# Products by halves of the tokens around two norms, on one Trainium2 core

**Trace summary.** How to read it: one execution, slowest core, us unless ns; L and a number is a source line. 1 busy time by engine, 2 the same in 40 slices (tenths; PEclk the granted TensorE clock), 3 DMA queues, 4 the chain that set the end, 5 groups by cost and what they waited for, 6 DMA issues and landing times.

```text
span 3146.1 us, 36003 instructions
## 1 busy us (share of the span) xinstructions
PE 2919.3 (93%) x14605; PEld 2358.0 (75%) x14628; DVE 1547.9 (49%) x1751; ACT 618.8 (20%) x970; POOL 1147.4 (36%) x529
## 2 busy tenths in 40 slices
PE   3999999499999999869989998999989999999997
PEld 3788888488888888656878576777778888888886
DVE  7753231733333333554999734666345333333337
ACT  3101121301111100123111464544112001111101
POOL 4533324644444444372433103100234444444441
PEclk6999999699999999877999998999999999999998
DMA  7341102011111111130222100000421111111111
GB/s 284 123 145 41 41 27 101 7 54 48 47 47 47 47 47 50 37 107 21 61 74 94 39 1 1 2 2 1 152 96 47 44 50 47 47 47 47 47 49 65
DMA packets 209036, 183.17 MB, mean 58 GB/s; under 512 B 19627, under 2 KB 194234, under 8 KB 208410
## 3 DMA queue, kind: packets, MB, share of 16 engines
q1 hardware_dynamic: 206618, 173.20, 17.6%
q10 hardware_dynamic: 2304, 8.39, 0.7%
HBM read 159.68 MB, written 20.97 MB: 57 GB/s over the span
## 4 chain that ended last, share of the span: by engine, by line
PE 78%; DVE 15%; POOL 2%; ACT 2%; issue 1%; DMA 1%; SPq 0%; DVEq 0%; POOLq 0%; ACTq 0%
PE PS L978 22%; PE PS L988 21%; PE PS L796 15%; DVE MB L1848 6%; PE PS L1140 4%; PE PS L1184 3%; PE PS L782 3%; PE PS L1090 2%; PE PS L1114 2%; POOL ACC L697 2%; DVE SQ L1616 1%; PE PS L1023 1%; DVE MSUM L1572 1%; POOL L L705 1%; PE PS L1106 1%
## 5 line engine op out<-in xcount | busy, mean ns | idle before, releaser
L668 POOL TENSOR_TENSOR WHI<-RAW,ZERO 128x1024 fp32r<-128x1024 f32 x208 | 397.4, 1911 | 1600.1 <-PE PS L796 523.8
L670 POOL TENSOR_TENSOR WLO<-RAW,WHI 128x1024 fp32r<-128x1024 f32 x208 | 573.0, 2755 | 16.4
L796 PE MATMUL PS<-H,WHI 128*128 128x512 f32 x1088 | 339.2, 393 | 9.4 <-DVE L L1526 7.9
L796 PE MATMUL PS<-L,WHI 128*128 128x512 f32 x1088 | 336.6, 391 | 0.0
L796 PE MATMUL PS<-H,WLO 128*128 128x512 f32 x1088 | 335.8, 390 | 0.0
L1770 DVE TENSOR_TENSOR FT<-RL 128x1024 f32<-128x1024 f32 x64 | 120.9, 1889 | 424.4 <-ACT RL L1339 424.4
L1339 ACT ACTIVATE RL<-PS 128x1024 f32<-128x1024 f32 x64 | 65.7, 1027 | 1181.1 <-PE PS L978 1173.5
L796 PEld LDWEIGHTS PS<-H,WHI 128*128 128x128 f32 x1088 | 203.6, 189 | 52.2 <-issue 9.1
L796 PEld LDWEIGHTS PS<-L,WHI 128*128 128x128 f32 x1088 | 205.1, 188 | 43.2
L796 PEld LDWEIGHTS PS<-H,WLO 128*128 128x128 f32 x1088 | 205.0, 188 | 43.1
L1973 DVE TENSOR_REDUCE NMX<-PS 128x1 f32<-128x128 f32 (+26 forms) x128 | 93.2, 728 | 191.0 <-PE PS L1093 123.0
(11 more groups left out here) (292 smaller groups left out, 5118.1 us busy)
## 6 DMA issues: line engine op xcount, KB each, us to landing
RAW<-w_fc SPq DMA_DIRECT2D x64, 512.0 KB, 3.7
RAW<-w_ff SPq DMA_DIRECT2D x64, 512.0 KB, 3.8
RAW<-w_in SPq DMA_DIRECT2D x54, 512.0 KB, 3.8
ADA<-w_ada SPq DMA_DIRECT2D x32, 512.0 KB, 5.1
x_scratch<-X SPq DMA_DIRECT2D x2, 4096.0 KB, 13.8
RAW<-w_out SPq DMA_DIRECT2D x16, 512.0 KB, 3.8
X<-x_scratch SPq DMA_DIRECT2D x2, 4096.0 KB, 14.5
gate_scratch<-GST ACTq DMA_DIRECT2D x16, 512.0 KB, 2.7
```

The source lines that it names most:

```text
L668: nc.gpsimd.tensor_add(WHI[j][:, 0:n], RAW[j][:, 0:n], ZERO[:, 0:1].to_broadcast([P, n])).then_inc(s_whi, 1)
L670: nc.gpsimd.tensor_sub(WLO[j][:, 0:n], RAW[j][:, 0:n], WHI[j][:, 0:n].bitcast(F32)).then_inc(s_w, 1)
L796: last = mm(bank(b + t), wt[:, k, :], a[:, k * S + t * HALF:k * S + (t + 1) * HALF], start=(k == 0 and n == 0), stop=(k == KC - 1 and n == 2))
```

**Old kernel.**

- median of 3 runs: 3149.35 us
- profiled execution: 3147.88 us, span 3146.1 us
- PE busy: 2919.3 us (93%)
- DVE busy: 1547.9 us (49%)
- ACT busy: 618.8 us (20%)
- POOL busy: 1147.4 us (36%)
- chain that ended last: PE 78%, DVE 15%, POOL 2%, ACT 2%

**Reference program.**

```python
def first_block(x, c, ...):
    mod = silu(c) @ w_ada + b_ada                      # 1024 -> 6 * 1024
    shift1, scale1, gate1, shift2, scale2, gate2 = split(mod, 6)
    h = rms_norm(x, g_pre_mix) * (1 + scale1) + shift1
    ... = split(h @ w_in)                              # 1024 -> 3584
    mix = concat([y_conv, y_ret]) @ w_out              # 1024 -> 1024
    x = x + gate1 * rms_norm(mix, g_post_mix)          # first mid norm
    h = rms_norm(x, g_pre_mlp) * (1 + scale2) + shift2
    f = square(relu(h @ w_fc1)) @ w_fc2                # 1024 -> 4096 -> 1024
    return x + gate2 * rms_norm(f, g_post_mlp)         # second mid norm

def second_block(x, ...):
    z = rmsnorm(x, attn_norm_g) @ w_in_2
    a_q, a_k, a_v, i_q, i_k, i_w, c_q, c_kv, k_r, g = split(z)
    # index scores from i_q, i_k, i_w pick the 256 best keys of each query
    y_a = sparse attention over the picked keys
    y_b = latent attention from c_q, c_kv, k_r
    x = x + (gates_0 * (y_a @ w_a) + gates_1 * (y_b @ w_b)) @ w_out_2
    return rmsnorm(x + square(relu(rmsnorm(x) @ w_ff1)) @ w_ff2)
```

**Modification.** It changes five things. The last products before each mid norm (all of w_out; the last two groups of the first MLP) and the first behind it (two groups of the MLP; the first tiles of w_in_2) run for one half of the tokens and then for the other, with the weights loaded and split once for each half. The norm of one half (a chain of small steps, numbered q = 0 to 3) is written beside the other half's products, on every engine. In these stretches ACT writes the weights' high parts, POOL only the low parts. Behind the second mid norm five gate tiles are taken for the first half ahead of the index keys. The opening is rebuilt too: x is normed by rows before a second transposition, blocks of w_ada for the scale go to TensorE directly and those for the shift stay on DVE, and the first two tiles run chunk by chunk (opening_pair) behind high parts from ACT and low parts from DVE.

```diff
+        HEAD, TAIL = 2, 2
+        BLOCKS1 = [(g, e) for e in range(2) for g in range(HEAD)]
+        BLOCKS2 = [(g, e) for e in range(2) for g in range(GROUPS - TAIL, GROUPS)]
...
+        Z_HALVES = [("iw", IW), ("iq", IQ), ("iq", IQ + P)]
+        Z_TILES = [(*z, 0) for z in Z_HALVES] + [("gate", GT + P * i, 0) for i in range(5)]
+        Z_OPEN = len(Z_TILES)
+        Z_TILES += [("akik", AK, None)] + [(*z, 1) for z in Z_HALVES]
+        Z_INDEX = len(Z_TILES)
+        Z_TILES += [("avkr", AV, None)]
...
+            for m in range(2 * KC):
+                k = m // 2
+                if m >= 12 and m % 2 == 0:
+                    sp.wait_ge(s_msum, k - 5)
+                elif m >= 12:
+                    sp.wait_ge(s_scale, k - 5)
+                c = D * ADA_GROUPS[1 - m % 2]
+                sp.dma_start(ADA_FIRST[m % 12][:, :], w_ada[k * P:(k + 1) * P, c:c + D]).then_inc(s_ada_first[m % 12], 16)
...
+            for h in range(4, 16):
+                load_w(W_OUT0 + h, w_tile(w_out, 0, KC, (h % 8) * P, P), KC, P)
...
+            def low_part(w):
+
+                pool.wait_ge(s_whi, w + 1)
+                nc.gpsimd.tensor_sub(WLO[w % 2][:, :], RAW[w % 2][:, :], WHI[w % 2][:, :].bitcast(F32)).then_inc(s_w, 1)
+
+            def chain_low(q, k):
+
+                e = q % 2
+                pool.wait_ge(c_n32, 4 * q + k + 1)
+                pool.wait_ge(c_hi, KC * q + k + 1)
+                nc.gpsimd.tensor_sub(half(L, k, e), N32S[x_side(q)][k % 2][:, :], half(H, k, e).bitcast(F32)
+                                     ).then_inc(c_lop, 1)
+
+            def chain_lows(q, k):
+                chain_low(q, k)
+                chain_low(q, k + 1)
+
+            for w in range(W_OUT0 + 2, M1.w + 2):
+                if w == W_OUT0 + 16:
+                    chain_lows(0, 0)
+                low_part(w)
+                if w == W_OUT0 + 16:
+                    chain_lows(0, 2)
...
+            pe.wait_ge(s_silc, 1)
+            pe.wait_ge(s_dlt, 1)
...
+                m = 2 * k + 1
+                pe.wait_ge(s_ada_first[m % 12], 16 * (m // 12 + 1))
+                for i in range(8):
+                    at = 64 + 8 * k + i
+                    last = mm(bank(6)[:, at:at + 1], ADA_FIRST[m % 12][:, i * P:(i + 1) * P], SILC[:, k:k + 1],
+                              start=True, stop=True)
+                last.then_inc(s_scale, 1)
+                pe.wait_ge(s_xs0, k + 1)
+                if k < 2:
+                    pe.wait_ge(s_xc, NB - 1 + k)
+                else:
+                    pe.wait_ge(s_xnc, k - 1)
...
+            def opening_pair():
+
+                for j in range(2):
+                    pe.wait_ge(s_w, j + 1)
+                pe.wait_ge(s_xnc, NB)
+                for k in range(KC):
+                    pe.wait_ge(s_nlo, k + 1)
+                    for j in range(2):
+                        hi, lo = k_n(WHI[j], KC, P), k_n(WLO[j], KC, P)
+                        for n, (wt, a) in enumerate(((hi, H), (hi, L), (lo, H))):
+                            for e in range(2):
+                                last = mm(bank(4 * j + e), wt[:, k, :], half(a, k, e),
+                                          start=(k == 0 and n == 0), stop=(k == KC - 1 and n == 2))
+                        if k == KC - 1:
+                            last.then_inc(s_mm, 1)
...
+            def chain_sums(q, stage):
+
+                e = q % 2
+                acc = YACCS[y_side(q)][e] if stage == 0 else XACC
+                pe.wait_ge(c_yac if stage == 0 else c_xac, KC * (q + 1))
+                for t in range(4):
+                    at = 4 * stage + t
+                    last = mm(bank(6)[:, at:at + 1], acc[:, t * P:(t + 1) * P], ones, start=True, stop=True)
+                last.then_inc(c_ss, 1)
+
+            def chain_spread(q, stage):
+
+                e = q % 2
+                pe.wait_ge(c_rs, 2 * q + stage + 1)
+                for t in range(4):
+                    last = mm(bank(2 + stage)[:, t * P:(t + 1) * P], RS[:, 4 * e + t:4 * e + t + 1].to_broadcast([P, P]),
+                              ident, start=True, stop=True)
+                last.then_inc(c_bc, 1)
+
+            def chain_products(q, p, k):
+
+                if p == 0 and k == (5 if q < 2 else 7):
+                    chain_sums(q, 0)
+                if p == 1 and k == 3:
+                    chain_spread(q, 0)
+                if q in (0, 3):
+                    if p == 6 and k == 0:
+                        chain_sums(q, 1)
+                    if p == 6 and k == 4:
+                        chain_spread(q, 1)
+                else:
+                    if p == 9 and k == 2:
+                        chain_sums(q, 1)
+                    if p == 9 and k == 6:
+                        chain_spread(q, 1)
+
...
+            def half_up(w, e, acts, ready=None, q=None, p=None):
+
+                pe.wait_ge(s_w, w + 1)
+                pe.wait_ge(*reads(w - 2))
+                hi, lo = k_n(WHI[w % 2], KC, P), k_n(WLO[w % 2], KC, P)
+                for k in range(KC):
+                    if ready is not None:
+                        ready(k)
+                    if q is not None:
+                        chain_products(q, p, k)
+                    for n, (wt, a) in enumerate(((hi, acts[0]), (hi, acts[1]), (lo, acts[0]))):
+                        last = mm(bank(w_bank(w)), wt[:, k, :], half(a, k, e),
+                                  start=(k == 0 and n == 0), stop=(k == KC - 1 and n == 2))
...
-            norm_products(5, 2 * KC)
-            halves_norm(0, 6, 3 * KC)
-            mlp_products(M1, (H, L), (FH, FL), None)
-            norm_products(7, 4 * KC)
-            halves_norm(1, 8, 5 * KC)
...
+            def half_blocks(m, blocks, q):
+
+                for n, (g, e) in enumerate(blocks):
+                    for i in range(8):
+                        t = 8 * n + i
+                        p = t - 16 * (q % 2 == 0)
+                        chain = q if 0 <= p < 16 else None
+                        if i < 4:
+                            ready = chain_ready(q - 1 + e) if i == 0 and n % 2 == 0 and m is M1 else None
+                            half_up(m.w + t, e, (H, L), ready, chain, p)
+                        else:
+                            half_down(m.w + t, e, (FH, FL), m.lo + 4 * n if i == 4 else None, chain, p)
+
+            half_blocks(M1, BLOCKS1, 1)
+            mlp_products(M1B, (H, L), (FH, FL), None)
+            half_blocks(M1T, BLOCKS2, 2)
 
...
+            for i, (_, _, e) in enumerate(Z_TILES):
+                if e is None:
+                    product(Z0 + i, ready=chain_ready(3) if i == Z_OPEN else None)
+                elif i < Z_OPEN:
+                    half_up(Z0 + i, e, (H, L), chain_ready(2) if i == 0 else None, 3, i)
+                else:
+                    half_up(Z0 + i, e, (H, L))
...
+            def high_part(w):
+
+                act.wait_ge(s_raw[w % 2], 16 * loads(w))
+                act.wait_ge(s_mm, w - 1)
+                A(WHI[w % 2][:, :], RAW[w % 2][:, :], ACT.Copy).then_inc(s_whi, 1)
...
+            def chain_act_short(q, p):
+
+                if p == -1:
+                    chain_root(q, 0)
+                if 1 <= p <= 4:
+                    chain_square(q, 2 * p - 2)
+                    chain_square(q, 2 * p - 1)
+                if p == 5:
+                    chain_root(q, 1)
+                    chain_high(q, 0)
+                    chain_high(q, 1)
+                if p == 6:
+                    for k in range(2, 6):
+                        chain_high(q, k)
+                if p == 7:
+                    chain_high(q, 6)
+                    chain_high(q, 7)
...
+                if i < 7:
+                    high_part(w + 2)
+                branch_squared(h, bank(w_bank(w)))
+                if i == 7:
+                    high_part(w + 2)
+                A(half(Y, i, e), bank(w_bank(w)), ACT.Copy, scale=MODA[:, 8 + i:9 + i]).then_inc(s_eva, 1)
+                if h >= 7:
+                    chain_act_short(0, h - 8)
...
             dve.wait_ge(s_silc, 1)
             for n in range(ADA_EARLY):
+                dve.wait_ge(s_xt, n + 1)
+                at = slice(n * D, (n + 1) * D)
+                V.tensor_scalar(XT[:, at], XT[:, at], RS[:, n:n + 1], None, ALU.mult).then_inc(s_xs0, 1)
                 weigh(n)
...
+            def chain_steps(q, first, last):
+
+                for k in range(first, last + 1):
+                    if k < KC:
+                        chain_scaled(q, k)
+                    if 1 <= k <= KC:
+                        chain_residual(q, k - 1)
+                    if k >= 2:
+                        chain_added(q, k - 2)
...
+            def chain_norms(q, first, last):
+
+                for k in range(first, last + 1):
+                    if k < KC:
+                        chain_normed(q, k)
+                    if 4 <= k < KC and q < 2:
+                        chain_shifted(q, k)
+                    if k >= 5:
```

(149 more changed lines are left out.)

697 lines of the change are left out of this document (405 added, 292 removed).

**Predicted.** It took TensorE's waits at the mid norms, DVE's threshold search behind the index scores and DVE's weighing in the opening as bounds. 46 + 28 + 30 - 10 = 94 us gain gave 3055 us, range 3030 to 3092 us.

**After the run.** New time over old: 0.9885, so faster.

The kernel takes 3109.14 us after the change (median of 4 runs, 3106.66 to 3119.95 us), against 3148.49 us before, measured beside it. The ratio is 0.9885, with a 95% interval of 0.9869 to 0.9901: about 39 us faster, where 94 us were forecast; the time lies above the forecast range of 3030 to 3092 us. The profiled execution has a span of 3104.9 us, against 3146.1 us.

A forecast was written before the change was run, and what follows sets the result against it.

The forecast's parts named there:

- put at 46 us: First mid norm: gain of 46 us, from 60 us of waits or norm work less 14 us that stay.
- 60 us: First mid norm before the change: about 60 us of the 81.84 us are waits or norm work, not products.
- about 8 us of sums and spreads: First mid norm: four sums and four spreads for both halves stay on TensorE, about 8 us.
- 6 us of stalls: First mid norm: some 6 us of stalls remain where the first half's 48 us chain meets eight tiles of 44 us.
- POOL's low part fits into a half tile: Half tiles: POOL owes only the low part, 2.76 us instead of 4.67 us, which fits into 5.5 us.
- the other side: Half tiles: late high parts on ACT and slow low parts make each 6.8 us, 120 us more, 3175 us; slower: 0.03.
- put at 28 us: Second mid norm: index scores start 28 us earlier after the MLP, so the threshold search on DVE starts earlier.
- 80 us to the index scores instead of 108 us: From the MLP's end to the scores: 71 us of tiles, about 4 us of sums, 5 of stalls; 108 us before.
- a flat 10 us for all half tiles: Some 90 half tiles with the new split: 10 us taken off the gain for late ACT parts.
- they cost time before the search and leave TensorE idle behind it: Gates moved ahead of the index scores: cost time before the search, TensorE idle behind it; no separate size given.
- put at 30 us: Opening: about 80 us instead of 110.1 us to the end of the first pair, gain 30 us.
- 2 us a block by DVE: Opening: weighing and scaling a block take about 2 us each with POOL quiet and end near 50 us.

**Why the prediction was wrong: the direction and the overlap at the first mid norm held, the size was more than twice too large.**

**What made the kernel faster.** The main gain is at the first mid norm. From the first w_out product to the third MLP group the trace has 324.8 us before and 294.5 us after, 30.3 of the 41.2 us between the spans. TensorE's waits there fell from 40.4 to 15.0 us, since the norm's steps run beside the other half's products; its busy time fell by 4.9 us. The forecast named this overlap as the source of the gain, and that step held. The gain of the whole kernel holds only as long as POOL is relieved: with the high parts of the half tiles put back on POOL and all else kept, the kernel took 3147.65 us, as much as before the change. This stretch then took 314.2 us, still 10.6 us less than before, and the second mid norm 658.9 us, 25.1 us more. The reverse, high parts on ACT without the halves, was not run.

**The first mid norm was put at 46 us and gave 30.3 us.** The forecast took 60 us for what the norm costs there besides the products, and left 14 us of it: about 8 us of sums and spreads and 6 us of stalls. The 60 us hold: 24 full tiles at 11.05 us each leave 59.7 of 324.8 us. After the change 29.4 us are left, and the term that failed is the stalls. They were 15.0 us (8.0 + 5.2 + 1.1 + 0.7), 14.3 of them for DVE. The sums and spreads took 9.1 us. The remaining 5 us or so, by difference, are products that ran slowly, a cost the forecast did not have; behind each of the two long waits, of 5.6 and 5.2 us, the granted clock was below 1.00 (0.68 and 0.75):

```profile
560.00:570.00 10.00, 10.00 (x37) 8.23 (x38) 3.77 (x4) 2.44 (x4) 2.37 (x1) 0.68 0.04 6
640.00:650.00 10.00, 9.99 (x33) 8.02 (x34) 7.57 (x9) 2.45 (x4) 2.39 (x1) 0.75 0.18 52
```

Putting one low part of the hidden layer ahead of two norm steps on DVE left the stretch at 294.5 us, so that one order is not what makes the stalls. How much of them is the amount of DVE's work (low parts, output sums and a share of the norm in each half block) and how much its meeting with ACT and POOL was not separated.

**Why the place of the high parts matters.** The prediction reckoned that POOL's low part fits into a half tile, and for the other side feared late weights. The mechanism is another one. With both steps on POOL, TensorE waited only 1.7 us for weights in the first stretch, but the waits for DVE grew from 14.3 to 27.8 us. DVE's addition of two SBUF operands took 0.68 us alone; when it started while a step of POOL ran, it ended about 0.55 us behind that step, after 2.88 us. With POOL busier that happened in four of seven cases instead of one, and the mean went from 997 to 1933 ns. An operation of DVE with one operand in PSUM took 675 and 676 ns. The Trainium skill, in GPSIMD Engine Reference, Key points, states that GpSimd shares its SBUF interfaces with VectorE and contends with VectorE instructions that have two SBUF inputs. This case's trace agrees, by the 2.88 us beside the 0.67 us of the operation with a PSUM operand, each started while POOL ran.

**The second mid norm was put at 28 us and gave nothing.** The prediction started to count behind the MLP: 80 us to the index scores instead of 108 us. The scores' first product had in fact started at 1421.0 us, so before it was 103.5 us; after, it was 89.0 us, and 7.7 us of these were a weight tile that waited behind eight other loads on its queue (with these loads issued one tile later, 7.0 us came back). That is a gain of 14.5 us. It was spent ahead of that point, and this is the step that failed: the MLP's last two groups, in halves and with a norm beside them, took 196.1 us, against 176.8 us for two plain groups at 353.5 us for four. Of these 19.3 us, 9.8 us are waits of TensorE. The prediction had only a flat 10 us for all half tiles, put down to late high parts on ACT, and no term for this tail. Together the stage is 4.8 us longer.

**The gates ahead of the scores were misjudged in part.** The prediction said that they cost time before the search and leave TensorE idle behind it. With three gates instead of five the way to the first score was 286.0 us instead of 285.1 us, so the other two cost nothing there: without them TensorE waited 11.0 us for the norm's chain of small steps (4.0 us for its reciprocal roots, 7.0 us for a weight part that stood behind it on POOL), about as long as two half tiles of 5.5 us take. Behind the search TensorE was indeed idle for longer, 24.6 us instead of 12.9 us before the change, 15.1 us of it in one wait for the latents' squares from DVE. But the stretch was 8.1 us shorter, since TensorE had 19.9 us less to do there: search and products had been close to balance before the change, with TensorE busy for 281.04 of 293.90 us. With three gates the stretch was 17 us longer (302.8 us instead of 285.8 us), as TensorE had more left to do once DVE had made the latents' squares.

**The opening was put at 30 us, gave 12 us at the end of the first pair and kept 6.** The forecast moved half of the weighing to TensorE and put its price there at nothing; the pace was taken as 2 us a block by DVE. DVE's two steps did take about 2.0 us (1.28 and 0.74 us), but TensorE took 5.01 us a block: eight products of one column each took 3.20 us at a granted clock of 0.50, and the transposition behind them 1.95 us. At a granted clock of 1.00 the first eight products took 1.92 us and a transposition 1.09 us, so by these two, as an estimate, TensorE would have set the pace with 3.0 us a block at the higher clock, too. With seven of the eight products left out the pair ended 24.7 us earlier and the kernel took 3085.94 us. A further part of the gain was given back at once: both tiles of the pair were worked to their last chunk together, so POOL could start on the third weight tile only at the end, and TensorE waited 4.1 us. With the second half of the pair taken tile by tile that wait was gone, and the first full product started 2.3 us earlier. The first w_out product started 5.9 us earlier there, but such a difference is partly the granted clock: in a run with the opening unchanged it started 2.7 us earlier, too.

**What to carry to other kernels.**

Work that is moved beside products does not vanish: count it on the engine that takes it, at the durations that this engine has beside its busiest neighbour, and ask which waits end on it afterwards. When a stretch in front of a serial stage is filled, measure to the start of that stage, from the last point where both kernels still run alike; a gain behind a point can be paid ahead of it. And when small products go to TensorE to relieve another engine, cost them by their number and at the clock of that stretch.

**What the runs showed of the hardware.**

TensorE was busy without a pause from 35 to 65 us, with transpositions and one-column products, and the granted clock stayed at 0.50, its lower level of 1.2 GHz. It had been 1.00 from 20 to 27 us, and was 0.50 behind a wait of 3.0 us. With seven eighths of the one-column products left out the granted clock was 0.50 from 30 to 35 us and 0.89 from 35 to 40 us, with TensorE busy for 4.56 and 4.51 of 5 us; the transposition of a block went from 1.95 to 1.06 us.

An addition of two SBUF operands on DVE (128x512, float32) took 0.68 us, and up to 2.89 us when it started while a step of POOL ran. In all 37 such additions in the timelines of the first mid norm, in the kernel after the change and in the one with both steps back on POOL, it then ended 0.54 to 0.56 us behind that step. The product with one operand in PSUM took 0.67 or 0.68 us, whether POOL ran or not.

The stretch of both attentions, which the experiments don't touch, took 440.4 to 457.3 us in the profiled executions, at a mean granted clock of 0.95 down to 0.93. Such a spread hides effects of 5 us in the whole time, and the stages of the traces had to decide.
